# Adding the output rows of the last two expert units on the chip instead of passing them through memory

**Profile.** How to read it: one execution, slowest core, us unless ns; L and a number is a source line. 1 busy time by engine, 2 the same in 40 slices (tenths; PEclk the granted TensorE clock), 3 DMA queues, 4 the chain that set the end, 5 groups by cost and what they waited for, 6 DMA issues and landing times.

```text
span 1094.8 us, 17860 instructions
## 1 busy us (share of the span) xinstructions
PE 907.2 (83%) x7242; PEld 489.3 (45%) x7242; DVE 361.8 (33%) x899; ACT 219.2 (20%) x457; POOL 141.3 (13%) x144
## 2 busy tenths in 40 slices
PE   4799999889998999989998869695959778685755
PEld 1464454558886864554543424242424233231222
DVE  1105486866554653533221202021111121100117
ACT  2212544323240412301111101011111010100102
POOL 0001005412160200010011101010111110100000
PEclk8898999998999999989999989898989898887978
DMA  9982550000414035423989999999999999999946
GB/s 371 392 313 77 192 196 3 0 2 3 123 30 139 4 122 245 186 106 122 410 346 423 424 417 418 399 421 386 405 402 403 376 421 381 417 380 382 361 177 263
DMA packets 47924, 291.24 MB, mean 266 GB/s; under 512 B 11456, under 2 KB 13632, under 8 KB 27216
## 3 DMA queue, kind: packets, MB, share of 16 engines
q1 hardware_dynamic: 38048, 270.75, 61.5%
q0 software_dynamic: 9792, 19.32, 4.7%
HBM read 284.89 MB, written 21.27 MB: 280 GB/s over the span
## 4 chain that ended last, share of the span: by engine, by line
PE 58%; DMA 31%; DVE 8%; issue 1%; ACT 1%; SPq 1%; DVEq 0%; POOLq 0%; ACTq 0%
PE ps L1744 53%; DMA arena<-in_w 26%; PE ps L1747 5%; DMA arena<-expert_rows 2%; DMA arena<-in_w_in 2%; DMA arena<-in_w_ada 1%; DVE arena L1193 1%; DVE arena L1422 1%; DVE arena L447 1%; DVE arena L1459 0%; DVE arena L1283 0%; DVE early L1266 0%; DMA expert_rows<-arena 0%; DVE arena L1725 0%; DVE arena L1282 0%
## 5 line engine op out<-in xcount | busy, mean ns | idle before, releaser
L1744 PE MATMUL ps<-arena 64*64 64x32 f32 (+9 forms) x5906 | 709.7, 390 | 134.1 <-DMA arena<-in_w 107.6
L1744 PEld LDWEIGHTS ps<-arena 64*64 64x64 f32 (+4 forms) x5906 | 345.1, 151 | 438.4 <-issue 372.9
L1525 DVE TENSOR_TENSOR arena<-arena,ps 128x256 f32<-128x256 f32 x36 | 15.2, 421 | 345.4 <-ACT arena L1047 345.4
L1047 ACT ACTIVATE arena<-ps 128x256 f32<-128x256 f32 x36 | 13.8, 383 | 358.9 <-PE ps L1744 358.9
L1747 PEld LDWEIGHTS ps<-const,arena 128*128 128x128 f32 x486 | 60.6, 169 | 46.1 <-issue 39.5
L1747 PE MATMUL ps<-const,arena 128*128 128x128 f32 x486 | 77.4, 289 | 2.4 <-DVE arena L1166 0.9
L710 POOL DMA_INDIRECT expert_rows<-modrow,arena x16 | 16.6, 1035 | 254.4 <-DVE arena L1665 191.3
L710 POOL DMA_INDIRECT expert_rows<-arena x17 | 17.6, 1034 | 237.3 <-DVE arena L1665 196.8
L1193 DVE SCALAR_TENSOR_TENSOR arena<-ps,col,arena 128x127 f32<-128x127 f32 (+1 forms) x60 | 24.9, 414 | 64.3 <-ACT arena L816 62.4
L1744 PE MATMUL ps<-arena,const 128*128 128x384 f32 (+4 forms) x144 | 32.6, 362 | 15.1 <-DMA arena<-expert_rows 14.3
L1744 PE MATMUL ps<-arena,small 128*32 128x512 f32 x192 | 27.1, 654 | 16.5 <-DMA arena<-in_w_ada 16.5
(11 more groups left out here) (232 smaller groups left out, 632.7 us busy)
## 6 DMA issues: line engine op xcount, KB each, us to landing
arena<-in_w SPq DMA_DIRECT2D x64, 2048.0 KB, 22.0
arena<-in_wd SPq DMA_DIRECT2D x64, 1024.0 KB, 21.8
arena<-in_w_ada SPq DMA_DIRECT2D x24, 1024.0 KB, 7.6
arena<-expert_rows SPq DMA_DIRECT2D x6, 1536.0 KB, 15.0
arena<-in_w_in SPq DMA_DIRECT2D x3, 2048.0 KB, 20.6
arena<-in_w_out SPq DMA_DIRECT2D x8, 512.0 KB, 6.2
arena<-mod_scratch SPq DMA_DIRECT2D x8, 512.0 KB, 8.8
arena<-in_w_in SPq DMA_DIRECT2D x1, 3072.0 KB, 23.2
```

What stands on the lines that cost most here:

```text
L1047: act.activation(sgl[n % 2], ps[:, 2 + n % 2, 0:FF], ACT.Silu).then_inc(sem("sg"), 1)
L1525: dve.tensor_tensor(hid[n % 2], sgl[n % 2], ps[:, 2 + n % 2, FF:2 * FF], ALU.mult).then_inc(sem("hid"), 1)
L1744: return pe.matmul(out, lhsT, rhs, start=start, stop=stop, skip_group_check=True)
```

**Timings so far.**

| | before |
|---|---|
| median of 3 runs | 1099.2 us (1097.52 to 1099.36) |
| the profiled execution: its own time | 1096.64 us |
| its span in the trace | 1094.8 us |
| PE busy | 907.2 us (83%) |
| DVE busy | 361.8 us (33%) |
| ACT busy | 219.2 us (20%) |
| DMA moved | 291.24 MB, mean 266 GB/s |
| mean granted PE clock | 0.918 |

**Task.**

```python
def moe(h, p):
    x2 = h.reshape(-1, h.shape[-1])
    ...
    _, eidx = lax.top_k(jnp.where(emask > 0, biased, -jnp.inf), TOP_K)     # TOP_K = 6
    wsel = jnp.take_along_axis(scores, eidx, axis=-1)
    wsel = wsel / jnp.sum(wsel, axis=-1, keepdims=True) * ROUTED_SCALE
    gates = jnp.sum(jax.nn.one_hot(eidx, N_EXPERTS, dtype=f32) * wsel[..., None], axis=-2).astype(h.dtype)

    def expert(acc, e):
        wg, wu, wd, ge = e
        y = (jax.nn.silu(x2 @ wg) * (x2 @ wu)) @ wd
        return acc + ge[:, None] * y, None

    routed, _ = lax.scan(expert, jnp.zeros_like(x2), (p['expert_wg'], p['expert_wu'], p['expert_wd'], gates.T))
    shared = (jax.nn.silu(x2 @ p['shared_wg']) * (x2 @ p['shared_wu'])) @ p['shared_wd']
    return (routed + shared).reshape(h.shape)
...
    x = x + gt_f * rmsnorm(moe(h, p), p['g_post_ffn'])
```

**Change tried.**

- The units come in another order: one pair is taken first, then P, S, T in turn. The last two units are a pair and a triple (they were two pairs).
- The rows of these last two units, `IN_PLACE`, are no longer scattered. DVE builds a matrix of zeros and ones (`tmat`: which slot belongs to which token) from the list of the unit; PE multiplies it with `yb` in six pieces of 128 tokens by 512 channels (f32), each into the one PSUM bank 7, and DVE adds each piece to `ysh`. The six pieces of the pair stand ahead of the last unit's first products, and so does the pair's third product. Of the last unit three pieces go this way; the other three (channels 512 to 1023) stay in PSUM, where PE adds `ysh` and the rows of the table to them.
- As the table's rows of these units aren't written, the whole table is set to zero by one DMA on POOL's queue, memory to memory (9.4 MB), right behind the fill of `slot_lists`. The first scatter waits for it.
- The table is read as soon as the scatters up to the third last unit have landed. The reads now go into ring slots 4, 0 and 1, each half when the products that use its slot are done: tiles 0 and 1 into the slots of the pair, tile 2 into a slot of the last unit.
- DVE and PE split the channels in 512 and 512 (were 640 and 384). DVE adds tiles 0 and 1 before the first final norm.
- The gate rows `Gf` go to other buffers and are loaded at another moment, and some semaphores are shared.

```diff
-    plan = [(r,) for r in range(N_STATIC)]
+    plan = [(r,) for r in range(N_STATIC)] + [kinds["P"].pop(0)]
     while any(kinds.values()):
-        for kind in "TPS":
+        for kind in "PST":
...
+YK_SLOT = [(E_N - 5 + t) % NSLOT for t in range(TT)]
+IN_PLACE = tuple(range(N_UNIT - 2, N_UNIT))
...
-PARTS = (slice(0, 640), slice(640, D))
+PARTS = (slice(0, 512), slice(512, D))
...
-        Gf = ar(27696, 2 * D).rearrange("p (s n) -> p s n", s=2)
-        yk = [ar(s, TOP_K * D) for s in (21552, 0, 6144)]
+        Gf = [xg[1], xg[2]]
+        yk = [ar(slot_at[u], TOP_K * D) for u in YK_SLOT]
+        tmat = ar(39600, 384).rearrange("p (t s) -> p t s", t=TT)
...
+        def added(m):
+            return 6 * len([u for u in IN_PLACE if u <= m])
...
# SP
-            sp.wait_ge(sem("dn_ps"), N_STEP)
-            sp.wait_ge(sem("scat"), 1)
+            for i in range(2):
+                sp.wait_ge(sem(f"d_sc{i}"), 16 * len([m for m in range(i, N_UNIT, 2) if m not in IN_PLACE]))
             for t in range(TT):
+                unit = LOADS[E_N - NSLOT + t][0]
+                sp.wait_ge(sem("gu_ps"), STEP_OF[unit] + 1)
                 src = yk_d[t * P * TOP_K:(t + 1) * P * TOP_K, :].rearrange("(p k) n -> p (k n)", k=TOP_K)
                 for hf in range(2):
+                    if hf:
+                        sp.wait_ge(sem("dn_ps"), STEP_OF[unit] + 1)
                     n = slice(hf * TOP_K * D // 2, (hf + 1) * TOP_K * D // 2)
                     sp.dma_start(yk[t][:, n], src[:, n]).then_inc(sem(f"d_big{2 * t + hf}"), 16)
...
# POOL
             pool.dma_start(list_d, A["c_list"]).then_inc(sem("d_list"), 16)
+            pool.dma_start(yk_d.rearrange("(p r) n -> p (r n)", p=P), A["c_zero"].partition_broadcast(P)
+                           ).then_inc(sem("d_list"), 16)
...
+            pool.wait_ge(sem("d_list"), 32)
             scatter(0)
             for n in range(1, N_UNIT):
                 if n + 3 < N_UNIT:
                     gather(n + 3)
-                scatter(n)
+                if n not in IN_PLACE:
+                    scatter(n)
...
# DVE
+            def tokens_of(m):
+                dve.wait_ge(sem("slist"), 2 + m - N_STATIC + 1)
+                if added(m) > 6:
+                    dve.wait_ge(sem("piece"), added(m) - 6)
+                for t in range(TT):
+                    ins = dve.tensor_scalar(tmat[:, t, :], iota1, lists[:, m, 3:4].bitcast(F32), -float(P * t),
+                                            ALU.subtract, ALU.is_equal)
+                ins.then_inc(sem("tmat"), 1)
+
+            def add_piece(m, i, half=False):
+                t, hf = (i, 0) if half else (i // 2, i % 2)
+                n = added(m) - 6 + i
+                dve.wait_ge(sem("piece"), n + 1)
+                y = ysh[:, t, 512 * hf:512 * hf + 512]
+                dve.tensor_tensor(y, y, ps[:, 7, :], ALU.add).then_inc(sem("added"), 1)
...
+                if n == N_STEP - 1:
+                    out_half(n - 1)
+                    tokens_of(m - 1)
+                    for i in range(6):
+                        add_piece(m - 1, i)
+                    hidden(n)
+                    break
...
+            tokens_of(N_UNIT - 1)
+            for t in range(TT):
+                add_piece(N_UNIT - 1, t, half=True)
             total(0, range(TOP_K))
-            total(1, range(3))
+            total(1, range(TOP_K))
             dve.wait_ge(sem("d_mb"), 144 + 32)
             final(0)
-            total(1, range(3, TOP_K))
             total(2, range(TOP_K))
             final(1)
             final(2)
...
# PE
+            def piece(m, i):
+                t, hf = i // 2, i % 2
+                at = added(m) - 6 + i
...
+                if at:
+                    pe.wait_ge(sem("added"), at)
+                mm(ps[:, 7, :], tmat[:, t, :], yb[m % 2][:, 512 * hf:512 * hf + 512]).then_inc(sem("piece"), 1)
...
             for n in range(2, N_STEP):
                 kind, m = STEPS[n]
+                if n == N_STEP - 1:
+                    down_step(n - 1)
+                    for i in range(6):
+                        piece(m - 1, i)
                 up_step(n)
...
+            last, before = N_UNIT - 1, added(N_UNIT - 1) - 6
+            pe.wait_ge(sem("yv"), N_STEP)
             pe.wait_ge(sem("ya"), N_STEP)
+            pe.wait_ge(sem("tmat"), len(IN_PLACE))
             for t in range(TT):
-                mm(ps[:, t, 0:D - 640], ident, ysh[:, t, PV], True, False)
+                pe.wait_ge(sem("added"), before + t)
+                mm(ps[:, 7, :], tmat[:, t, :], yb[last % 2][:, DV]).then_inc(sem("piece"), 1)
+                mm(ps[:, t, :], tmat[:, t, :], yb[last % 2][:, PV], True, False)
+                mm(ps[:, t, :], ident, ysh[:, t, PV], False, False)
+            for t in range(TT):
                 for k in range(TOP_K):
                     pe.wait_ge(sem(f"d_big{2 * t + 2 * k // TOP_K}"), 16 * (3 * KC // NRING + 1))
-                    ins = mm(ps[:, t, 0:D - 640], ident, yk[t][:, k * D + 640:(k + 1) * D], False, k == TOP_K - 1)
+                    ins = mm(ps[:, t, :], ident, yk[t][:, k * D + 512:(k + 1) * D], False, k == TOP_K - 1)
                 ins.then_inc(sem("rows_ps"), 1)
```

More of the change, by code:

```diff
@@ L436, in lanes, with rows_taken @@
             return ap.unsqueeze(1).unsqueeze(1).to_broadcast([P, 2, 4, ap.shape[1]])
+        def added(m):
+            return 6 * len([u for u in IN_PLACE if u <= m])
+        def rows_taken(eng, m):
+            if m < 2:
+                return
+            if m - 2 in IN_PLACE:
+                eng.wait_ge(sem("piece"), added(m - 2))
+            else:
+                eng.wait_ge(sem(f"d_sc{m % 2}"), 16 * len([u for u in range(m % 2, m, 2) if u not in IN_PLACE]))
         def unit_list(m):
@@ L730, in _ @@
             for i in range(2):
-                pool.wait_ge(sem(f"d_sc{i}"), 16 * ((N_UNIT + 1 - i) // 2))
+                pool.wait_ge(sem(f"d_sc{i}"), 16 * len([m for m in range(i, N_UNIT, 2) if m not in IN_PLACE]))
             with pool.If(flag > 0):
-                pool.wait_ge(sem("d_list"), 16)
+                pool.wait_ge(sem("d_list"), 32)
+                pool.wait_ge(sem("xt2"), N_UNIT)
                 pool.wait_ge(sem("dve_over"), 4 + 5 * TT + 1)
@@ L1088, in _ @@
                     tokens_t(m + 1)
-                out_half(n - 1)
+                if n < N_STEP - 1:
+                    out_half(n - 1)
                 hidden_t(n)
@@ L1665, in list_of @@
                     ins = dve.tensor_copy(lists[o:o + w, m, 2:3].bitcast(F32), ps[o:o + w, 7, c + 2:c + 3])
+                    if m in IN_PLACE:
+                        own(ins)
+                        ins = dve.tensor_scalar(lists[o:o + w, m, 3:4].bitcast(F32), ps[o:o + w, 7, c + 1:c + 2],
+                                                NONE + 1.0, None, ALU.add)
                 ins.then_inc(sem("slist"), 1)
+            def tokens_of(m):
[12 more added lines that the diff above has]
+                dve.tensor_tensor(y, y, ps[:, 7, :], ALU.add).then_inc(sem("added"), 1)
             for n in range(2, N_STEP):
                 kind, m = STEPS[n]
+                if n - 2 > S_LAST and m - 2 in IN_PLACE:
+                    for i in range(6):
+                        add_piece(m - 2, i)
+                if n == N_STEP - 1:
+                    out_half(n - 1)
+                    tokens_of(m - 1)
[3 more added lines that the diff above has]
+                    break
                 hidden(n)
@@ L1680, in _ @@
                     slots_of(u)
+                if kind == "E" and m - 1 in IN_PLACE:
+                    tokens_of(m - 1)
             out_half(N_STEP - 1)
@@ L1716, in total @@
                     dve.wait_ge(sem(f"d_big{2 * t + 2 * k // TOP_K}"), 16 * (3 * KC // NRING + 1))
-                    ins = dve.tensor_tensor(ysh[:, t, DV], ysh[:, t, DV], yk[t][:, k * D:k * D + 640], ALU.add)
+                    ins = dve.tensor_tensor(ysh[:, t, DV], ysh[:, t, DV], yk[t][:, k * D:k * D + 512], ALU.add)
                     own(ins) if k < TOP_K - 1 else tell(ins, "moe")
@@ L1723, in final @@
                 own(dve.reciprocal(rx[:, t:t + 1], rx[:, t:t + 1]))
[L1724 removed]
+                for n, y in ((DV, ysh[:, t, DV]), (PV, ps[:, t, :])):
                     own(dve.scalar_tensor_tensor(out=ysh[:, t, n], in0=y, scalar=rx[:, t:t + 1],
[L1726 removed]
+                                                 in1=Gf[s][:, n], op0=ALU.mult, op1=ALU.mult))
                     tell(dve.tensor_tensor(res[:, t, n], res[:, t, n], ysh[:, t, n], ALU.add), "fin")
+            tokens_of(N_UNIT - 1)
+            for t in range(TT):
+                add_piece(N_UNIT - 1, t, half=True)
             total(0, range(TOP_K))
[L1730 removed]
+            total(1, range(TOP_K))
             dve.wait_ge(sem("d_mb"), 144 + 32)
             final(0)
[L1733 removed]
             total(2, range(TOP_K))
@@ L2347, in parts_of @@
```

(29 more changed lines are left out.)

36 lines of the change are left out of this document (17 added, 19 removed).

**Outcome.** The kernel now needs 1.4% more time.

| | before | after |
|---|---|---|
| median | 1099.28 us (1097.52 to 1101.05) | 1113.83 us (1111.33 to 1117.84) |
| ratio to before | | 1.0143, 95% interval 1.0118 to 1.0168 |
| the profiled execution: its own time | 1096.64 us | 1114.4 us |
| its span in the trace | 1094.8 us | 1112.6 us |
| PE busy | 907.2 us (83%) | 923.3 us (83%) |

What follows compares the result with a forecast made beforehand. Weight stream bounds the expert stretch to 1034.5 us, then serial work; adding pieces 4, last unit 14.5, `tmat` 0.7, products 23 to 26.5, norm/adds 5.5 to 7, output 2.3 gives 1084.5 to 1089, against 1094.8. Predicted 1090 us, 1083 to 1097 in 8 of 10.

Steps and rivals of the forecast that it cites:

- the zeroing of the table: Setting the whole table to zero by DMA: said to fall where the DMA is idle, with no term in the sum.
- strongest way to slower: New unit order leaves the weight stream short of free slots; zeroing delays mixer loads: 1103 us; slower at all 0.07.
- The serial pieces: Six products and adds ahead of the last unit, about 0.7 us each, some 10 us in series, about 4 unhidden.
- the wait of 17 us: Wait for the last first-product weights before the last unit, said to hide all but about 4 us of the pieces.
- The gain: After the last weights: scatter (3.1 us) and nearly all of the table read (24.4 us) leave the serial path.
- The prediction's terms for that stretch: Last unit's products and scaling 14.5 us, `tmat` 0.7, 27 products 23 to 26.5, last norm and adds 5.5 to 7, output 2.3.
- The order of units: In the expert stretch, the new order may starve the weight stream early by 1 or 2 us.

**Why the prediction was wrong.**

The prediction said 1090 us, 9 us faster; the change measured 1113.8 us, 14.6 us slower. Its sum ended at 1084.5 to 1089 us of the trace, and the trace ended at 1112.6: 16.3 us of the difference arose in the mixer, where the sum has no term, and 9.3 us ahead of the last unit, where it has 4 us and the trace has 13.3.

**The main cause: a transfer in a stretch of idle DMA engines was taken to be free.** The prediction said that the zeroing of the table, 9.4 MB from memory to memory, falls where the DMA is idle, and gave it no term. It cost 11.2 us when it was put alone into the kernel before (1109.62 against 1098.38 us), and 13.5 us came back when the changed kernel issued the same transfer some 150 us later (1113.83 to 1100.31 us). That is the measured slowdown of 14.6 us but for some 1 us. TensorE (PE) waited for none of the data that moved there, but its instructions, as the evidence below has it, come through the same engines: with the transfer PE paused 8.7 us in total, against 0.7 us before, each time a multiple of 256 instructions after the last pause, and at two of the same places in the program when the transfer was issued 14 us later. At 24 short products a microsecond, PE needs a new block of 256 every 5 to 8 us there. Around the pauses the granted clock fell too (mean 0.97 to 0.86 from 280 to 340 us, down to the lower level, 1.2 GHz, in single stretches), so that the same 1,072 products were busy for 44.0 instead of 38.3 us; with the pauses that makes up the loss. The cost of the transfer is shown by adding it alone and by moving it alone. That the pauses are loads of instructions is an inference, from their spacing, from their lack of any releaser, and from a DMA queue named "instruction" whose packets keep step with PE (59 packets in the whole kernel before, where PE has 56.6 times 256 instructions); no run showed one such load from issue to landing.

The Trainium skill, "Runtime: NRT & Kernel Launch", section "Instruction fetch mechanics", says that an engine's instructions are refilled in blocks of 256 through a DMA queue of the sequencer's own, the cost "mostly hidden". The trace agrees on the 256; it does not agree on hidden, once another transfer fills the DMA engines: 8.7 us of pauses.

**The prediction's strongest way to slower named the zeroing, with a wrong mechanism.** It spoke of loads of the mixer that come late. They did (512 KB in 35.4 us instead of 4.7, and GpSimd waited 10.9 us for one of them), but the chain of waits through the mixer, most of it TensorE, has none of these loads in it: with the zeroing alone put into the kernel before and issued only after they had landed, the kernel lost 15.5 us, not less. The price was too low as well: this way ended at 1103 us, and the kernel took 1113.8. The Trainium skill's page "DMA: Bandwidth & Descriptors", section "Queues, rings and completion order", says that a DMA engine takes turns between queues packet by packet. With the zeros written as rows of 4 KB that load took 20.6 us instead of 35.4 and the pauses shrank from 8.7 to 6.7 us, which agrees; the time fell by only 2.3 us, within the noise, so the size of the packets is at most the smaller part.

**The serial pieces: a term of 4 us that measured 12 to 13.** The prediction let "the wait of 17 us" for the last first-product weights hide all but 4 us of the pair's six pieces. The pieces themselves were sized well (11.4 us to the end of the last add, against "some 10"). Two things failed. The 17 us were the time of the transfer, not of a wait: PE stood idle for 4.45 us of them before, and for 13.3 us with the new order of units alone. And the pieces can't start inside it: they need the pair's third product, and the weights of that product land just ahead of the last first-product weights, 519.8 us after the first routed weights went out, where the wait ends at 524 to 525 us. Then come 5.5 us of product, for which the sum has no term there, 1.4 us of scaling and `tmat`, and 10.6 us of pieces until the last unit can start, so that the pieces lie wholly behind the wait. Putting the pieces between the last unit's own products won 4.6 us; leaving the pair's rows to the scatter, and so having no pieces there at all, won 12 us (1100.31 to 1088.33 us; from the first routed weights to the last unit 525.1 us instead of 537.4).

**The gain was forecast rightly.** From the start of the last unit to the end the kernel before took 60.2 us. The prediction's terms for that stretch (14.5, 0.7, 23 to 26.5, 5.5 to 7, 2.3) sum to 46 to 51 us, and the trace has 48.3; the 27 products took 23.4 us. Neither the scatter nor the read of the table was on the chain any more.

**The order of units** was given 1 to 2 us, and measured 1.6 us alone, with an interval from nothing to 3.6 us. That it would starve the weight stream was a real possibility in the prediction; it did not. With one unit in place the new order is even needed: with the old one that kernel took 1096.4 us instead of 1088.3, as the weights of the pair's third product then come behind the last first-product weights.

So the change gains 11.9 us and loses 13.3 us at the end, which leaves it about level, and the loss in the mixer, most of it the zeroing, makes it 14.6 us slower. Both losses can be undone and the gain kept: with the zeroing moved behind the mixer and only the last unit's rows added on the chip, the kernel takes 1088.3 us and, measured again, 1087.2 us, against 1099.7 and 1100.4 us of the kernel before beside it (ratio 0.9888, 95% interval 0.9861 to 0.9915).

**What to carry to other kernels.**

Idle DMA engines are not free to use while TensorE runs many short products: by all that these runs show, its instructions come the same way. So put a bulk transfer beside long products, and look for pauses with the releaser "issue" at equal counts of instructions. Take the length of a wait from the idle time of the engine and not from the time of the transfer that ends it. A wait can only hide work whose inputs are there when it begins; trace each added instruction back to the transfer that it needs, and look where that transfer stands in the queue against the one being waited for. And take work off the path in the smallest portion that does it: with the zeroing moved, one unit in place gained 11 us; two gained nothing with their pieces ahead of the last unit, and 4 us with the pieces between its products.

**What the runs showed of the hardware that was not expected.**

- Beside a transfer of 9.4 MB from memory to memory, which nothing in the mixer waits for, TensorE paused for 0.5 to 4.6 us at a time, 8.7 us in all, at multiples of 256 of its instructions (128 products and 128 weight loads, or three times as many, between two pauses).
- The queue "instruction" (q8) moved one packet of 16 KB for about every 256 instructions of TensorE: 11 packets for 2,846 instructions in 60 us, 14 for 3,621 in 440 us.
- Behind such pauses the granted clock was 0.50 for stretches of 6 to 15 us, with TensorE busy for 70 to 89% of them.
- The same transfer beside long products (174 in 40 us) cost nothing that could be told (222.9 us from the same group of products in the mixer to the first routed weights, 223.9 in the kernel before without it), although stores, gathers and weights ran beside it.
- Beside it, a load of 512 KB took 35.4 us instead of 4.7 us, and 20.6 us when the big transfer was cut in rows of 4 KB.
